# First layer's output projection: three rounded products per tile instead of one fp32 product

**Trace summary.** One profiled execution on the slowest core, in us unless ns is written; L12 is line 12 of the kernel. 1 busy time (PEld: TensorE's weight loads), 2 busy tenths in 40 slices (PEclk: granted clock), 3 DMA queues, 4 the chain that ended last, 5 costly groups with the idle time before them and its releaser, 6 DMA issues.

```text
span 1705.4 us, 27301 instructions
## 1 busy us (share of the span) xinstructions
PE 1653.8 (97%) x10574; PEld 1406.9 (82%) x10574; DVE 1346.6 (79%) x1657; ACT 936.2 (55%) x988; POOL 58.7 (3%) x66
## 2 busy tenths in 40 slices
PE   7998999999999999899999999999999999999997
PEld 6977888899999897787977888878887888888876
DVE  4877775576556697776578989998999989998996
ACT  3644423243433563442336777776777777776864
POOL 1000000000000100000003100000000000000100
PEclk9999999999999999999999999999999999999999
DMA  7533223365552452342375999999999999999980
GB/s 262 208 114 122 95 100 116 122 222 174 180 192 99 151 198 83 117 143 76 133 278 197 406 391 379 372 358 378 373 375 352 359 373 387 370 380 369 375 345 26
DMA packets 63254, 415.53 MB, mean 244 GB/s; under 512 B 9232, under 2 KB 9904, under 8 KB 15264
## 3 DMA queue, kind: packets, MB, share of 16 engines
q1 hardware_dynamic: 54432, 393.61, 61.5%
q0 software_dynamic: 5264, 16.82, 2.7%
q10 hardware_dynamic: 3440, 3.41, 0.6%
HBM read 402.30 MB, written 11.51 MB: 243 GB/s over the span
## 4 chain that ended last, share of the span: by engine, by line
PE 87%; DVE 8%; ACT 2%; issue 1%; DMA 1%; POOL 0%; DVEq 0%; ACTq 0%; SPq 0%; POOLq 0%
PE mA L2360 60%; PE mW L2360 25%; PE mA L2272 1%; DVE ring_low L1266 1%; DVE slots_rounded L1693 1%; PE mW L2363 0%; DMA slots<-in_w_in_dram 0%; DVE V L2125 0%; DVE SCR L1857 0%; PE mW L2245 0%; DVE BIG L1926 0%; DVE SQ L2104 0%; DVE SQ L2107 0%; DMA small<-in_m_dram 0%; DVE SCR L1534 0%
## 5 line engine op out<-in xcount | busy, mean ns | idle before, releaser
L1266 DVE TENSOR_TENSOR ring_low<-ring,WH 128x2048 fp32r<-128x2048 f32 x216 | 496.9, 2311 | 34.8 <-ACT WH L866 33.4
L866 ACT ACTIVATE WH<-ring 128x2048 fp32r<-128x2048 f32 x212 | 405.5, 1919 | 101.8 <-PE mA L2360 60.9
L2360 PE MATMUL mA<-XH,slots_rounded 128*128 128x264 f32 x1696 | 363.2, 290 | 3.9 <-DVE SCR L1609 2.8
L2360 PEld LDWEIGHTS mA<-XH,slots_rounded 128*128 128x128 f32 x1696 | 277.9, 189 | 12.5 <-issue 5.7
L2360 PE MATMUL mA<-WH,XEH 128*128 128x512 f32 x704 | 279.8, 397 | 4.2 <-issue 2.5
L2360 PE MATMUL mA<-WH,XEL 128*128 128x512 f32 x704 | 275.7, 392 | 0.0
L2360 PE MATMUL mA<-ring_low,XEH 128*128 128x512 f32 x584 | 231.0, 396 | 0.0
L2360 PE MATMUL mA<-XL,slots_rounded 128*128 128x264 f32 x672 | 192.9, 287 | 0.0
L2360 PEld LDWEIGHTS mA<-WH,XEH 128*128 128x128 f32 x704 | 132.1, 188 | 37.6 <-issue 4.9
L2360 PEld LDWEIGHTS mA<-WH,XEL 128*128 128x128 f32 x704 | 132.1, 188 | 30.3
L2360 PEld LDWEIGHTS mA<-XL,slots_rounded 128*128 128x128 f32 x672 | 127.0, 189 | 3.3 <-issue 2.2
(11 more groups left out here) (472 smaller groups left out, 2843.2 us busy)
## 6 DMA issues: line engine op xcount, KB each, us to landing
ring<-in_moe_dram SPq DMA_DIRECT2D x216, 1024.0 KB, 6.6
slots<-in_w_in_dram SPq DMA_DIRECT2D x58, 1024.0 KB, 4.9
more_ring<-in_moe_dram SPq DMA_DIRECT2D x48, 1024.0 KB, 7.0
slots<-in_ffn_up_dram SPq DMA_DIRECT2D x22, 1024.0 KB, 5.0
slots<-in_ffn_down_dram SPq DMA_DIRECT2D x12, 1024.0 KB, 4.8
slots<-in_w_branch_dram SPq DMA_DIRECT2D x8, 1024.0 KB, 4.9
slots<-in_w_out_dram SPq DMA_DIRECT2D x8, 1024.0 KB, 5.0
y_rows<-XTH POOLq DMA_DIRECT2D x8, 256.0 KB, 11.7
```

What stands on the lines that cost most here:

```text
L866: nact.activation(WH[:, HI_SLOT[j % PAIR], :], expert_slot(j), ACT.Copy).then_inc(weights_hi, 1)
L1266: v.tensor_tensor(expert_low(j), expert_slot(j), WH[:, HI_SLOT[j % PAIR], :].bitcast(F32), ALU.subtract)\
L2360: return nc.tensor.matmul(out, w, x, start=start, stop=stop, skip_group_check=True)
```

**Timings so far.**

| what | value |
|---|---|
| median of three runs | 1701.08 us |
| the profiled execution's own time | 1707.23 us |
| span of the profile | 1705.4 us |
| granted TensorE clock, mean | 0.991 |
| busy: PE, weight loads, DVE, ACT | 1653.8, 1406.9, 1346.6, 936.2 us |
| chain that ended last: PE, DVE, ACT | 87%, 8%, 2% |

**Reference program.**

```python
u = x @ w_in[l] + b_in[l]                     # mixer inputs and merge gates
up = einsum('blgc,gcd->blgd', branches, w_branch[l])        # 4 branches
merged = einsum('blgd,blgd->bld', sigmoid(gates), up)
m_out = merged @ w_out[l]                     # 1024 x 1024: the projection in question
x = layer_norm(alpha * x + m_out)
f = swiglu(x) if l == 0 else moe(x)           # 2816 wide; top-2 of 8 experts in layer 1
x = layer_norm(alpha * x + f)
```

**Patch.** In the first layer alone, the output projection's four weight slots are rounded by ScalarE into places that are free by then (two regions of the input projections' outputs and the gate ring) and VectorE subtracts for the remainders. The merged branches are rounded by ScalarE two tiles at a time into XH, and VectorE writes their remainders into XL. TensorE then runs three fp32r products for each pair of input and output tile. For the first slot it runs input tiles 0 to 5 of both output tiles ahead of tiles 6 and 7, and it waits for each pair of remainders rather than for the last merge. The first FFN weights are rounded and split in between, in a new order. The second layer keeps its plain matmuls. Cut are the hunks that add the names of the new steps to the counting tables.

```diff
--- before.py
+++ after.py
...
@@ -394,6 +394,8 @@
         slots_rounded = sb("slots_rounded", [P, SLOTS, SLOT], F32R, at=where["slots"])
         mg_rounded = sb("mg_rounded", [P, SLOT], F32R, at=where["BIG"] + 4 * (NU + GR) * T)
         gt_rounded = sb("gt_rounded", [P, SLOT], F32R, at=where["BIG"] + 4 * NU * T)
+        dead_rounded = sb("dead_rounded", [P, SLOT], F32R, at=where["BIG"] + 4 * TMQ * T)
+        kept_rounded = sb("kept_rounded", [P, SLOT], F32R, at=where["BIG"] + 4 * TMO * T)
         HH, HL = sb("HH", [P, FT, T], F32R, at=where["BIG"]), sb("HL", [P, FT, T], F32R)
         FWH = sb("FWH", [P, 4, SLOT], F32R)
         assert end[0] <= where["SCR"] + 4 * 12416
@@ -630,11 +632,16 @@
                     ups = KT * (RG, ML, GL, RW).index(g)
                     of_up[l, g] = Weight(A["w_branch"][l, g], UP_SLOT[l], pe_of.at("mg.up", l, ups + KT - 1))
             for p in range(4):
-                of_out[l, p] = Weight(A["w_out"][l, p], RAW[l][(len(PAIRS) + p) % 4], pe_of.at("mg.out", l, 2 * p + 1))
+                rounded = (dead_rounded, kept_rounded, gt_rounded, dead_rounded)[p][:, :], ("out", p % 3)
+                of_out[l, p] = Weight(A["w_out"][l, p], RAW[l][(len(PAIRS) + p) % 4], pe_of.at("mg.out", l, 2 * p + 1),
+                                      None if l else rounded)
             if l == 0:
                 for i in range(2 * FC + 12):
                     source = A["ffn_up"][i] if i < 2 * FC else A["ffn_down"][i - 2 * FC]
                     of_ffn.append(Weight(source, FF_SLOTS[i % SLOTS], ffn_used(i), (FWH[:, i % 4, :], ("ffn", i % 4))))
+                first = of_out[l, 0].split
+                for n, w in enumerate((of_out[l, 0], of_out[l, 1], of_ffn[0], of_out[l, 2], of_ffn[1], of_out[l, 3])):
+                    w.split = first + n
 
         expert_in = [(7, 8, 9, 10, 2, 6, 3, 4, 5, 0, 1)[k] for k in range(XSLOTS)]
         uses0 = landings + [0] * (XSLOTS - SLOTS)
@@ -1187,7 +1194,31 @@
                 act.wait_ge(*dve_of.at("rw.state", l, NC - 1))
                 store(O["rS"][l], SS[:, :, NC, :])
                 head_norm("n0", slice(0, 2))
+
+                def round_out(p):
+
+                    w = of_out[l, p]
+                    act.wait_ge(*w.landed)
+                    if p < 2:
+                        act.wait_ge(*pe_of.at("rw.y", l, 1))
+                    elif p == 2:
+                        act.wait_ge(*dve_of.at("mg.up", l, 4 * KT - 1))
+                    else:
+                        act.wait_ge(*pe_of.at("mg.out", l, 1))
+                    nact.activation(w.rounded, w.raw, ACT.Copy).then_inc(hi_done, 2)
+
+                if l == 0:
+                    round_out(0)
                 fill("rest")
+                if l == 0:
+                    round_out(1)
+                    act.wait_ge(*pe_of.at("gate.tile", l, NG - 1))
+                for i in range(4):
+                    act.wait_ge(*dve_of.at("ms.sum", l, i if l == 0 else 3))
+                    if l == 0:
+                        nact.activation(XH[:, 2 * i:2 * i + 2, :], MG[:, 2 * i:2 * i + 2, :], ACT.Copy).then_inc(*act_of.step(f"n0.hi{i}"))
+                    else:
+                        act.sem_inc(*act_of.step(f"n0.hi{i}"))
 
                 def norm(i):
 
@@ -1234,8 +1265,11 @@
                 if l == 0:
                     act.wait_ge(*dve_of.at("rw.branch", l))
                     act.wait_ge(decoded_out, 16 * DECODED)
-                    for i in range(3):
-                        round_ffn(i)
+                    round_ffn(0)
+                    round_out(2)
+                    round_ffn(1)
+                    round_out(3)
+                    round_ffn(2)
                 if l == DEPTH - 1:
                     act.wait_ge(*dve_of.at("ms.sum", l, 3))
                     for j in range(AHEAD):
@@ -1675,6 +1709,12 @@
                 if name == "rw.dy rest":
                     yield from named(v.tensor_reduce(OO[:, 0:2, TP:T], DX, AX_X, ADD), "rd.dout")
 
+            def merged_low(i):
+
+                dve.wait_ge(*act_of.at(f"n0.hi{i}", 0))
+                done(v.tensor_tensor(XL[:, 2 * i:2 * i + 2, :], MG[:, 2 * i:2 * i + 2, :], XH[:, 2 * i:2 * i + 2, :].bitcast(F32), SUB),
+                     f"n0.lo{i}")
+
             def streamed():
 
                 l, up, n, behind = layer[0], 0, 0, []
@@ -1712,6 +1752,8 @@
                         ins = v.tensor_tensor(MG[:, 2 * q2:2 * q2 + 2, :], MG[:, 2 * q2:2 * q2 + 2, :], V8[:, 6:8, :], ADD)
                         if g == RW:
                             done(ins, "ms.sum", q2)
+                            if l == 0 and q2:
+                                merged_low(q2 - 1)
                         else:
                             own = tail_step(ins)
                             dve.wait_ge(tail_link, own)
@@ -2042,7 +2084,22 @@
                 link(ins)
                 link(v.tensor_tensor(OO[:, 0:2, :], OO[:, 0:2, :], kx, ADD))
                 done(v.tensor_tensor(rr, OO[:, 0:2, :], GG, MUL), "rw.branch")
+
+                def split_out(p):
+
+                    w = of_out[l, p]
+                    dve.wait_ge(*w.hi(1))
+                    v.tensor_tensor(w.low, w.raw, w.rounded.bitcast(F32), SUB).then_inc(lo_done, 2)
+
+                if l == 0:
+                    split_out(0)
                 fill("rest")
+                if l == 0:
+                    merged_low(3)
+                    split_out(1)
+                else:
+                    for i in range(4):
+                        dve.sem_inc(*dve_of.step(f"n0.lo{i}"))
 
                 def split_ffn(i):
 
@@ -2082,10 +2139,14 @@
                         dve.wait_ge(*act_of.at("ln.sq", l, 4 * n + 2))
                         v.tensor_tensor(V8[:, 0, :], V8[:, 0, :], V8[:, 6, :], ADD).then_inc(*dve_of.step("ln.squares", n))
 
+                if l == 0:
+                    split_ffn(0)
                 for i in range(KT):
                     finish(0, i, "out", "mg.out")
                     if l == 0 and i in (1, 3):
-                        split_ffn(i // 2)
+                        split_out(i // 2 + 2)
+                    if l == 0 and i == 2:
+                        split_ffn(1)
                     if l == DEPTH - 1 and i == 0:
                         dve.wait_ge(state_out, 16 * STORES * DEPTH)
                         dve.wait_ge(decoded_out, 16 * DECODED * DEPTH)
@@ -2811,8 +2872,27 @@
                 pe.wait_ge(*dve_of.at("rd.dout", l))
                 head_norm("n0", (0, 1))
                 fill("rest")
-                pe.wait_ge(*dve_of.at("ms.sum", l, 3))
-                for p in range(4):
+                if l == 0:
+                    for p in range(4):
+                        w = of_out[l, p]
+                        pe.wait_ge(*w.lo(1))
+                        wh, wl = (x.rearrange("p (k n) -> p k n", k=KT) for x in (w.rounded, w.low))
+                        order = [(q, k) for some in ((range(6), range(6, 8)) if p == 0 else (range(KT),)) for q in range(2) for k in some]
+                        for q, k in order:
+                            if k == 0:
+                                free(numbers["out", l, 2 * p + q])
+                            if p == q == 0 and k % 2 == 0:
+                                pe.wait_ge(*dve_of.at(f"n0.lo{k // 2}", l))
+                            for a, x in ((wh, XH), (wh, XL), (wl, XH)):
+                                ins = mm(acc("out", l, 2 * p + q), a[:, k, P * q:P * q + P], x[:, k, :],
+                                         k == 0 and a is wh and x is XH, k == KT - 1 and a is wl)
+                            if k == KT - 1:
+                                ins.then_inc(*pe_of.step("mg.out", 2 * p + q))
+                                if p == 2 and q == 0:
+                                    mean_of_first(0)
+                else:
+                    pe.wait_ge(*dve_of.at("ms.sum", l, 3))
+                for p in range(4 if l else 0):
                     for n, _ in enumerate(plain_pair("out", "mg.out", l, 2 * p, of_out[l, p], [MG[:, k, :] for k in range(KT)])):
                         if p == 2 and n == KT - 1:
                             mean_of_first(0)
```

More of the change, by code:

```diff
@@ L302 @@
     ("rw.p4", 2), ("rw.p8", 2), ("rw.et", 2), ("rw.wt", 2), ("n0.sq", 1),
-    ("n0.log", 1), ("n0.root", 1), ("ln.sq", 8), ("ln.dsq", 2), ("ln.sqrt", 2), ("ln.x", 6),
+    ("n0.log", 1), ("n0.root", 1), ("n0.hi0", 1), ("n0.hi1", 1), ("n0.hi2", 1), ("n0.hi3", 1), ("ln.sq", 8), ("ln.dsq", 2), ("ln.sqrt", 2), ("ln.x", 6),
     ("ff.tanh", 11),
@@ L317 @@
     ("rw.q0", 2), ("rw.q1", 2), ("rw.q2", 2), ("rw.v0", 2), ("rw.e", 6),
-    ("rw.z", 4), ("rw.state", 4), ("rw.y", 2), ("n0.centred", 1),
+    ("rw.z", 4), ("rw.state", 4), ("rw.y", 2), ("n0.centred", 1), ("n0.lo0", 1), ("n0.lo1", 1), ("n0.lo2", 1), ("n0.lo3", 1),
     ("rw.branch", 1), ("ms.sum", 4), ("mg.out", 8), ("ln.sum", 2), ("ln.shifted", 2), ("ln.centred", 2),
```

**Forecast.** TensorE was taken to bound the projection's end, norm and FFN: 5.5 us off its products, 4.7 us after the later start, 4.0 us after VectorE's queue, so 1701.1 - 4.0 = 1697.1 us, range 1694.5 to 1700.3.

**Outcome.** Run time went up by 0.64%.

The changed kernel takes 1714.02 us (median of six runs, 1711.65 to 1721.25), the kernel before 1701.93 us beside it (six runs, 1699.61 to 1708.9). The ratio is 1.0064, 95% interval 1.0046 to 1.0082: slower, where 4 us less were forecast.

What follows compares the result with a forecast made beforehand.

Steps and rivals of the forecast that it cites:

- Three rounded products cost less than one plain one: Output projection, TensorE: 192 fp32r products take 23.3 us instead of 28.8 us for 64 plain ones, 5.5 us off.
- VectorE's remainders delay the start: Projection's start: third remainder ready near 313.4 us instead of the last merge's 311.2 us; 4.7 us gained at the last product.
- VectorE's queue sets the end of the projection: Projection's end: centring and sums, some 8 us, follow the last split; last residual add near 336.9 us, 4.0 us gained.
- Norm and FFN follow unchanged and are bound by TensorE, so that the shift stays: Behind the projection: the 4.0 us gain carries through to the kernel's end, 1701.1 to 1697.1 us.
- The strongest way to be slower: VectorE's four splits and four remainders, 12.0 us, hide behind nothing: about 1707.6 us; slower by over 0.2% given 0.08.

Runs made afterwards that it cites:

- second trace: The kernel before, unchanged, run once more for another trace: 1699.64 us, a span of 1697.8 us.

**Why the prediction was wrong.**

The forecast was 1697.1 us, 4.0 us less, and it came out about 11 us more (1.0064 of the kernel before). The main cause is the fetch of instructions at a loop far behind the change: 64 plain fp32 products became 192 rounded ones, TensorE's stream ahead of the experts' loop grew by 128 instructions (10638 matmuls on the page instead of 10574, and as many weight loads), and the loop's start came to lie one product ahead of the end of a fetched block. Each of the two jumps back then cost 5.2 and 5.75 us of idle TensorE and some 2 us of slower clock behind it. With eight instructions of padding ahead of the loop (two tiny matmuls that change no data), and nothing else changed, the changed kernel took 0.9997 of the time before.

Lengths of stages in us, from the traces of the kernel before (its second trace), the changed kernel, and the changed kernel with the eight instructions:

| from, to | before | changed | changed + 8 |
|---|---|---|---|
| last read of the RWKV state, last residual add | 52.57 | 47.81 | 47.79 |
| to the FFN's first product | 9.39 | 9.39 | 9.40 |
| to the experts' first products behind the routing | 553.62 | 555.03 | 555.02 |
| to the final sums' positions | 776.49 | 792.68 | 780.21 |

Step by step:

- **Three rounded products cost less than one plain one, 5.5 us off TensorE: held, nearly in full.** The last 180 products of the projection took 22.24 us, 0.124 us each, where 0.121 was said.
- **VectorE's remainders delay the start: held.** TensorE stood 1.29 us for the third remainder, and the third and fourth came one behind the other.
- **VectorE's queue sets the end of the projection, which leaves 4.0 us of the gain: a small miss.** The last weight split ended at 326.0 us where about 329 was said, TensorE's last product ended at 333.59 us, and VectorE began the last residual add 0.04 us later. VectorE kept up, TensorE set the end, and the gain is 4.8 us.
- **"Norm and FFN follow unchanged and are bound by TensorE, so that the shift stays": this step failed.** It looked at data alone. The FFN's first block of 96 products took 13.50 us instead of 11.96 (13.47 us with the eight instructions of padding), at a granted clock of 0.58 from 343 to 347 us where the kernel before had 1.00, though TensorE idled the same 1.97 us ahead of it in both (lines below). That left 3.3 us of the gain at the start of the experts in this pair of traces; in the kernel before alone the stretch from the FFN's first product to there took 559.9 us in one trace and 553.6 us in the other, so the 3.3 us are not established. Then the experts' loop, which the forecast left out, gave back 15.1 us up to the last scatter of expert rows, by the two waits for instructions of 5.2 and 5.75 us and the slower clock behind them; the tail gave back another 1.1 us.
- **The strongest way to be slower, 12 us of VectorE's new work that hides behind nothing, for 1707.6 us: not what happened.** That work hid, and the projection gained. That this time lies on the side where the kernel came out is luck.

Busy time by stretch at the start of the FFN (stretch and its length in us; busy us and instructions of PE, of weight loads, of DVE, ACT and POOL; granted clock, DMA share, GB/s), first of the changed kernel, then of the second trace of the kernel before:

```profile
343.00:347.00 4.00, 3.98 (x20) 3.98 (x21) 3.86 (x8) 1.60 (x3) 0.00 (x0) 0.58 0.54 223
347.00:351.00 4.00, 2.54 (x20) 2.55 (x21) 3.86 (x8) 1.76 (x4) 0.00 (x0) 1.00 0.91 383
```

That the loop's start is the cause rests on three shifts by tiny matmuls that change no data. Eight instructions more in the changed kernel took the gap away (1.0064 to 0.9997). 128 more in the kernel before, with its plain projection, brought it there, 136 did not (1.0108 and 1.0033). And 240 more in the changed kernel, 16 short of 256, moved it by exactly eight products of two instructions. The profile's line of the instruction queue tells the same; in the changed kernel:

```profile
q8 instruction: 91, 1.49, 0.3%
```

and in the changed kernel with the eight instructions:

```profile
q8 instruction: 89, 1.46, 0.3%
```

Packets, megabytes, share: 16384 bytes each, and two fewer, one for each jump. The kernel before with 128 more has 91 as well, with 136 more 89. The queue's records in the trace show the order in time. In the changed kernel a packet starts at 1102.8 us and TensorE goes on at 1105.3; the next starts only at 1108.6 us and TensorE goes on at 1111.0, though each is under way for 1 us only. With the eight instructions the packets start at 1103.1 and 1109.9 us, and the second finds TensorE still busy with the first block.

The Trainium skill, in "Runtime: NRT & Kernel Launch", section "Instruction fetch mechanics", says that instructions come in blocks of 16 KiB, 256 of them, that a taken branch to a block that isn't held "forces a DMA fetch of the target page before execution can continue", and that crossing a block's end is mostly hidden. The first two agree with these traces: a stop of 1.1 to 1.4 us at the jumps where TensorE waited for no data, and 240 more instructions that acted as 16 fewer. The third does not hold right behind a jump, where the crossing cost 5.2 and 5.75 us.

Why the change is worth about nothing even with the loop's start mended (0.9997, interval 0.9981 to 1.0013, or -3.2 to +2.2 us) is less sure. A longer stream cost time with the plain projection as well: the kernel before with 136 instructions of padding holds as many TensorE instructions as the mended one (10642 matmuls on the page of each), and took 1.0033 of the kernel before. At equal length the rounded projection is thus 0.36% faster, about 6 us, of which 2.0 us is the padding's own time (the FFN's first product came 11.41 us after the last residual add instead of 9.39): some 4 us left, an estimate about as large as the noise of the two ratios. With the loop's start badly placed in both the same comparison gives 0.44% (1.0064 and 1.0108).

Where the gain goes shows late in the mended kernel. In its trace TensorE waited 2.26 us in the last expert for the rows summed by VectorE, and went on at the slower clock; timeline of PE, 1595 to 1660 us:

```profile
1623.49 1.39 PE L2317 MATMUL mW<-con,summands 128*128 128x128 f32 x6 [2.26 <-DVE summands L1481]
```

From the experts' start it is level with the kernel before up to this wait and 3.7 us behind after it. The rows come through a scatter and a gather by DMA, whose way from the first's issue to the second's took 9.65 us in that trace and 7.80 us in the kernel before, where TensorE did not wait. The wait does not need the rounded projection: the kernel before with 136 instructions of padding has it too, its scatter and gather 10.06 us apart; timeline of PE, 1595 to 1660 us:

```profile
1629.93 1.16 PE L2256 MATMUL mW<-con,summands 128*128 128x128 f32 x6 [1.73 <-DVE summands L1447]
```

TensorE waits there, for 0.91 to 2.26 us, in each of the five traces with more instructions, and in neither of the two traces of the kernel before. How more instructions would bring the wait, and why the clock fell at the FFN's start, was not tried by an experiment: both stay open.

**What to carry to other kernels.**

A change that adds or removes instructions moves every loop behind it in the instruction stream, so its time can be set by a place that it never touches. When a result disagrees with a stage that did what was forecast, compare the waits called issue behind each jump before looking for a collision of data; here two tiny matmuls of padding told that it was the loop's place. A loop's start wants room up to the end of its block of instructions: one product ahead of the block's end left gaps of 5.2 and 5.75 us, nine products 3.65 and 4.13 us, and the kernel before, whose loop starts 128 instructions further from that end, has none.

**What the runs showed of the hardware.**

- Two blocks fetched behind one jump do not come back to back: the second packet of instructions started 5.9 us after the first in the changed kernel, and 6.5 us at the second jump, though each was under way for 0.9 to 1.0 us.
- A stop of TensorE of 5.2 us was followed by a granted clock of 0.50 (1.2 of 2.4 GHz) for the next 10 products: they came 0.43 us apart instead of 0.23 us.
- The same 1.97 us of idle TensorE ahead of the FFN was followed by the full clock in two traces of the kernel before and by a granted clock of 0.58 from 343 to 347 us in the changed kernel. These runs do not tell why.
